# Strassen's seven half-size products in the second MLP matrix of three of four token blocks

## The diff under test

In blocks 1 to 3 the second product is split into 2 by 2: the output channels and the hidden channels of the weight in halves, and the tokens in halves of 256. Seven products of half size (28 groups of 16 matmuls with 256 columns) stand for eight. Five of the seven take sums or differences of weight quarters: VectorE makes them once (20 pieces of 128 x 2048 in bf16, 15 during block 0's `down`, 5 in block 1's `up`), they are stored to memory, and read again in each block into eight buffers that lie where the two unused weight quarters were. Products on sums of `hid` take them from VectorE too. Each finished product is added, gated by plus or minus, to one or two quarters of the residual. Block 0 keeps the plain product, with the order of its output channels and of the weight loads changed. The last block's two token halves end in the sixth and the seventh product.

```diff
+DORD = (0, 4, 1, 5, 2, 6, 3, 7)
+W2L = (0, 1, 4, 5, 2, 6, 3, 7)
+PRODS = ("diag", "top", "bottom", "a22", "right", "a11", "left")
+STREAMED = ("diag", "top", "bottom", "right", "left")
+SUMS_OF = ("diag", "top", "bottom", "right", "left")
...
+    ws_d = nc.dram_tensor("wsum_scr", [20, 128, 16, 128], BF16, kind="Internal").ap()
+    h3_d = nc.dram_tensor("h3_scr", [128, 8, 512], BF16, kind="Internal").ap()
...
+    part = [at("part%d" % i, [128, 16, 128], BF16, R2 + 32 * KB + (8 * (i // 2) + (4 if i % 2 == 0 else 32)) * KB)
+            for i in range(8)]
+    hx = at("hx", [128, 16, 256], BF16, off_h)
+    wsum = [at("wsum%d" % i, [128, 16, 128], BF16, off_h + (24 + 4 * i) * KB) for i in range(2)]
...
+    def group(b, m, j):
+        return 8 + 28 * (b - 1) + 4 * m + j
...
+        def keep_sum(i):
+            j, c = i // 5, i % 5
+            e.wait_ge(v_ws, i + 1)
+            e.dma_start(out=ws_d[4 * STREAMED.index(SUMS_OF[c]) + j], in_=wsum[i % 2][:]).then_inc(d_ws[i % 2], 16)
...
+                e.dma_start(out=h3_d, in_=hT[:, 3, :, :]).then_inc(d_h3s, 16)
...
+                if b == 1:
+                    for i in range(15):
+                        keep_sum(i)
...
+                if b == 1:
+                    for i in range(15, 20):
+                        keep_sum(i)
+                    e.wait_ge(d_ws[0], 176)
+                    e.wait_ge(d_ws[1], 176)
+                    e.dma_start(out=hT[:, 3, :, :], in_=h3_d).then_inc(d_h3r, 16)
...
             e.wait_ge(pe_1, 32 * (b + 1))
...
+                if f == 0 and b < 3:
                     e.wait_ge(a_h2, 8 * b + k + 1)
+                elif f == 0 and k == 0:
+                    e.wait_ge(d_h3r, 32)
...
-        def down(p, j):
-
-            i = 8 * p + j
-            cs = PART[p]
-            if p == 0:
-                e.wait_ge(d_w2[j], 16)
+        def down(i):
...
+        def product(b, m, j):
+            kind = PRODS[m]
+            i = group(b, m, j)
+            e.wait_ge(v_2, i - 2)
+            if kind == "a11":
+                w = w2[:, j, 0:16, :]
+            elif kind == "a22":
+                w = w2[:, 4 + j, 16:32, :]
+            else:
+                n = piece_at(b, m, j)
+                e.wait_ge(d_part[n % 8], 16 * (n // 8 + 2))
+                w = part[n % 8][:]
+            for f in range(16):
+                if kind == "diag":
+                    if j == 0 and f % 4 == 0:
+                        e.wait_ge(v_hx, 5 * (b - 1) + f // 4 + 1)
+                    r = hx[:, f, :]
+                elif kind == "top":
+                    r = hid[:, 16 + f, 256:512]
+                elif kind == "bottom":
+                    r = hid[:, f, 0:256]
+                elif kind == "a22":
+                    if j == 0 and f == 0:
+                        e.wait_ge(v_hd, 3 * (b - 1) + 2)
+                    r = hid[:, 16 + f, 0:256]
+                elif kind == "right":
+                    r = hid[:, 16 + f, 256:512]
+                elif kind == "a11":
+                    if j == 0 and f == 0:
+                        e.wait_ge(v_hx, 5 * b)
+                    r = hx[:, f, :]
+                else:
+                    if j == 0 and f == 0:
+                        e.wait_ge(v_hd, 3 * b)
+                    r = hid[:, f, 256:512]
+                ins = e.matmul(banks[W2B[i % 3]][:, 0:256], lhsT=w[:, f, :], rhs=r, start=f == 0, stop=f == 15)
             ins.then_inc(pe_2, 1)
...
-            for j in range(8):
-                down(b, j)
-        for j in range(8):
-            down(4, j)
-            if j == 1:
-                sum3(3)
+            if b == 0:
+                for i in range(8):
+                    down(i)
+            else:
+                for m in range(7):
+                    for j in range(4):
+                        product(b, m, j)
+                        if b == 3 and m == 5 and j == 1:
+                            sum3(3)
...
+            if i < 2:
+                e.wait_ge(d_x1r[i], 16)
+            e.scalar_tensor_tensor(out=xx[:, j % 4, :], in0=banks[W2B[i % 3]][:], scalar=modL[:, 40 + j:41 + j],
+                                   in1=xx[:, j % 4, :], op0=ALU.mult, op1=ALU.add).then_inc(v_2, 1)
+            if i > 0:
...
+        def add_product(b, m, j):
+            kind = PRODS[m]
+            i = group(b, m, j)
+            t0, t1 = slice(0, 256), slice(256, 512)
+            up_left = (x2a[b], j, t0, False)
+            up_right = (x2a[b], j, t1, False)
+            low_left = (x2b, 4 + j, t0, False)
+            low_right = (x2b, 4 + j, t1, False)
+            uses = {"diag": (up_left, low_right), "top": (up_left[:3] + (True,), up_right),
+                    "bottom": (low_left, low_right[:3] + (True,)), "a22": (up_left, low_left), "right": (up_left,),
+                    "a11": (up_right, low_right), "left": (low_right,)}[kind]
+            e.wait_ge(pe_2, i + 1)
+            if m == 0 and j == 0:
+                e.wait_ge(d_x1r[0], 16 * (b + 1))
+                e.wait_ge(d_x1r[1], 16 * (b + 1))
+            elif m > 0:
+                e.wait_ge(v_2, i - 3)
+            for xx, jj, cs, minus in uses:
+                gate = hv[:, NGT2 + jj:NGT2 + jj + 1] if minus else modL[:, 40 + jj:41 + jj]
+                ins = e.scalar_tensor_tensor(out=xx[:, jj % 4, cs], in0=banks[W2B[i % 3]][:, 0:256], scalar=gate,
+                                             in1=xx[:, jj % 4, cs], op0=ALU.mult, op1=ALU.add)
+            ins.then_inc(v_2, 1)
...
+        def weight_sums(j):
...
+            e.wait_ge(d_w2[j], 16)
+            e.wait_ge(d_w2[4 + j], 16)
+            if j == 0:
+                e.wait_ge(d_h3s, 32)
+            terms = {"diag": (a11, a22, ALU.add), "top": (a11, a12, ALU.add), "bottom": (a21, a22, ALU.add),
+                     "right": (a12, a22, ALU.subtract), "left": (a21, a11, ALU.subtract)}
+            for c in range(5):
+                i = 5 * j + c
+                if i >= 2:
+                    e.wait_ge(d_ws[i % 2], 16 * (i // 2 + 1))
+                p, q, op = terms[SUMS_OF[c]]
+                e.tensor_tensor(out=wsum[i % 2][:], in0=p, in1=q, op=op).then_inc(v_ws, 1)
...
+        def hidden_diag(b, q):
+            if q == 0 and b == 1:
+                e.wait_ge(d_out[0], 16)
+                e.wait_ge(d_out[1], 16)
+            elif q == 0:
+                e.wait_ge(pe_2, group(b - 1, 5, 3) + 1)
+            e.wait_ge(v_1, 32 * b + 16 + 4 * (q + 1))
+            e.tensor_tensor(out=hx[:, 4 * q:4 * q + 4, :], in0=hid[:, 4 * q:4 * q + 4, 0:256],
+                            in1=hid[:, 16 + 4 * q:20 + 4 * q, 256:512], op=ALU.add).then_inc(v_hx, 1)
...
+        def hidden_rest(b, n):
+            q11, q12 = hid[:, 0:16, 0:256], hid[:, 0:16, 256:512]
+            q21, q22 = hid[:, 16:32, 0:256], hid[:, 16:32, 256:512]
+            if n == 0:
+                e.wait_ge(pe_2, group(b, 0, 3) + 1)
+                e.tensor_tensor(out=hx[:], in0=q12, in1=q22, op=ALU.subtract).then_inc(v_hx, 1)
+            elif n == 1:
+                e.wait_ge(pe_2, group(b, 1, 3) + 1)
+                e.wait_ge(v_hx, 5 * b)
+                e.tensor_tensor(out=q22, in0=q21, in1=q22, op=ALU.add).then_inc(v_hd, 1)
+            elif n == 2:
+                e.wait_ge(v_hd, 3 * (b - 1) + 1)
+                e.tensor_tensor(out=q21, in0=q21, in1=q11, op=ALU.subtract).then_inc(v_hd, 1)
+            else:
+                e.tensor_tensor(out=q12, in0=q11, in1=q12, op=ALU.add).then_inc(v_hd, 1)
...
@@ -1432,12 +1590,42 @@
                     normalise2(3, f - 5)
                 if b > 0 and f == 5:
                     final(b - 1, range(8))
-            for j in range(8):
-                residual2(b, j)
-        for j in range(8):
-            residual2(4, j)
-            if 2 <= j < 6:
-                final(3, (2 * j - 4, 2 * j - 3))
+                if b == 1 and f == 7:
+                    weight_sums(3)
+                if b > 0 and f >= 19 and f % 4 == 3:
+                    hidden_diag(b, f // 4 - 4)
+            if b == 0:
+                for i in range(8):
+                    residual2(i)
+                    if i % 2 == 1 and i < 7:
+                        weight_sums(i // 2)
+            else:
+                for m in range(7):
+                    for j in range(4):
+                        add_product(b, m, j)
+                        if m == 0 and j == 3:
+                            hidden_rest(b, 0)
+                        if m == 1 and j == 3:
+                            hidden_rest(b, 1)
+                        if m == 2 and j == 1:
+                            hidden_rest(b, 2)
+                        if m == 3 and j == 0:
+                            hidden_rest(b, 3)
+                        if m == 5 and j > 0 and b < 3:
+                            add3(b, j)
+                        if m == 6 and b < 3:
+                            add3(b, 4 + j)
+                        if b == 3 and m == 4:
```

(116 more changed lines are left out.)

## The program it belongs to

```python
def sq_relu_mlp(h, w1, w2):
    return jnp.square(jax.nn.relu(h @ w1)) @ w2      # h @ w1: 1024 -> 4096, @ w2: 4096 -> 1024
...
x = x + gt2 * sq_relu_mlp(modulate(rms_norm(x, g_mlp[i]), sh2, sc2), w1[i], w2[i])
...
return rms_norm(x, g_final)                          # per sample: 2048 tokens x 1024
```

## Baseline

| What | Before |
|---|---|
| time, median of 3 runs | 1067.65 us (1066.96 to 1076.6) |
| span of the profiled execution, slowest core | 1068.1 us |
| TensorE matmuls busy | 979.3 us (92%) |
| VectorE busy | 550.2 us (52%) |
| ScalarE busy | 496.7 us (47%) |
| share of the chain that ended last: `down` matmuls | 21% |
| share of the chain that ended last: `up` matmuls | 21% |
| memory traffic, mean over the span | 127 GB/s |
| granted TensorE clock, 660 to 1030 us | 1.00 |

### Its profile

One profiled execution on the slowest core, in us unless ns is written; L12 is line 12 of the kernel. 1 busy time (PEld: TensorE's weight loads), 2 busy tenths in 40 slices (PEclk: granted clock), 3 DMA queues, 4 the chain that ended last, 5 costly groups with the idle time before them and its releaser, 6 DMA issues.

```text
span 1068.1 us, 14811 instructions; the slowest of 8 cores (1061.8 to 1068.1 us)
## 1 busy us (share of the span) xinstructions
PE 979.3 (92%) x5070; PEld 470.0 (44%) x5070; DVE 550.2 (52%) x754; ACT 496.7 (47%) x679; POOL 166.1 (16%) x166
## 2 busy tenths in 40 slices
PE   2588798999999889999997999999999999999996
PEld 0234433444444434344443444444444444444685
DVE  5588665677887787634477742124211421223224
ACT  3375464988898898713433453003310331023211
POOL 4101110533552300107314010000000000000000
PEclk9689899999999999999999999999999999999998
DMA  9973012454536323593245989902020102001202
GB/s 227 186 201 76 17 15 41 58 86 70 74 57 97 46 29 46 80 225 136 80 159 101 201 176 161 214 16 79 1 80 1 60 20 79 1 1 79 80 1 80
DMA packets 23098, 91.75 MB, mean 86 GB/s; under 512 B 2545, under 2 KB 7282, under 8 KB 15986
## 3 DMA queue, kind: packets, MB, share of 16 engines
q0 software_dynamic: 12960, 45.09, 27.4%
q1 hardware_dynamic: 10066, 45.71, 12.4%
HBM read 119.11 MB, written 16.78 MB: 127 GB/s over the span
## 4 chain that ended last, share of the span: by engine, by line
PE 77%; DVE 7%; DMA 7%; issue 5%; ACT 2%; POOL 2%; DVEq 0%; SPq 0%; ACTq 0%; POOLq 0%
PE bank L629 21%; PE bank L612 21%; PE bank L529 5%; PE bank L587 5%; PE bank L510 4%; PE bank L557 3%; PE bank L425 3%; DMA wma<-wma 3%; PE bank L495 3%; PE bank L437 2%; PE bank L406 2%; PE bank L574 2%; PE bank L518 2%; DMA xb<-x 1%; DMA wg_s<-wg 1%
## 5 line engine op out<-in xcount | busy, mean ns | idle before, releaser
L629 PE MATMUL bank<-hid,w_s 128*128 128x512 bf16 (+1 forms) x1280 | 222.5, 336 | 0.0
L612 PE MATMUL bank<-hT,w_s 128*128 128x512 bf16 x1024 | 222.3, 379 | 0.0
L629 PEld LDWEIGHTS bank<-hid,w_s 128*128 128x128 bf16 x1280 | 125.2, 98 | 96.7
L612 PEld LDWEIGHTS bank<-hT,w_s 128*128 128x128 bf16 x1024 | 100.2, 98 | 122.2 <-issue 2.3
L910 ACT ACTIVATE hid<-bank 128x512 bf16<-128x512 f32 x128 | 76.4, 597 | 133.3 <-PE bank L612 133.2
L1271 DVE TENSOR_TENSOR hid<-hid 128x512 bf16<-128x512 bf16 x128 | 53.6, 425 | 141.4 <-ACT hid L910 141.3
L1491 POOL TENSOR_SCALAR dg<-identf_s,vecs 128x128 bf16<-128x128 f32 x32 | 74.0, 2323 | 40.2 <-PE bank L437 40.2
L510 PE MATMUL bank<-hT,wg_s 128*128 128x512 bf16 x256 | 61.5, 387 | 4.8 <-ACT g2b L860 3.9
L587 PE MATMUL bank<-mg,wout_s 128*128 128x512 bf16 x256 | 58.2, 387 | 7.0 <-DVE xp L1246 4.4
L557 PE MATMUL bank<-hT,wg_s 128*128 128x512 bf16 x256 | 56.5, 379 | 3.2 <-ACT g L876 1.9
L425 PE MATMUL bank<-hT,wx 128*128 128x512 bf16 x256 | 57.7, 379 | 0.0
(11 more groups left out here) (165 smaller groups left out, 1249.1 us busy)
## 6 DMA issues: line engine op xcount, KB each, us to landing
w_s<-w POOLq DMA_DIRECT2D x16, 1024.0 KB, 29.0
xb<-x SPq DMA_DIRECT2D x8, 1024.0 KB, 12.0
wmb_s<-wmb POOLq DMA_DIRECT2D x16, 512.0 KB, 7.4
xp<-x SPq DMA_DIRECT2D x8, 1024.0 KB, 9.3
x_scr<-xp SPq DMA_DIRECT2D x8, 1024.0 KB, 9.8
wma<-wma POOLq DMA_DIRECT2D x4, 1024.0 KB, 20.4
x2a<-x_scr SPq DMA_DIRECT2D x4, 1024.0 KB, 6.2
x2b<-x_scr SPq DMA_DIRECT2D x4, 1024.0 KB, 8.8
```

The costliest lines, as they stand in the source:

```text
L612: ins = e.matmul(banks[W1B[i % 4]][:], lhsT=w1[:, ff, k, :], rhs=hT[:, b, k, :], start=k == 0, stop=k == 7)
L629: ins = e.matmul(banks[W2B[i % 3]][:, 0:cs.stop - cs.start], lhsT=w2[:, j, f, :], rhs=hid[:, f, cs], start=f == 0, stop=f == 31)
```

## Expected

TensorE was taken to set the end in the MLP, with most of the saving given back in waits: 1067.65 - 19.7 + 8 + 12 + 2 = 1070 us, range 1055 to 1082 us.

## Measured

The edit cost 1.8% of the run time.

The changed kernel took 1089.71 us (median of 4 executions, 1089.28 to 1090.82), 21 us more than the 1068.58 us of the kernel before beside it (median of 4). The ratio of the two is 1.0183, with a 95% interval of 1.0151 to 1.0214, so the kernel became slower. In all comparisons here, executions in which the cores of one die ran at a visibly lower clock are left out.

The account below looks back on a forecast made before the run.

Parts of the forecast that it names:

- The saving of 19.7 us by fewer matmuls: MLP blocks 1 to 3: seven half-size products save 6.3, 6.3 and 7.0 us, 19.7 us if TensorE is fed.
- The sums in block 0, taken as 8 us: Block 0, VectorE: three sets of weight sums, 30 us, delay the last residual additions and block 1's relu; 8 us lost.
- The residual for the first of seven products, taken as 12 us with 2 us for the other waits: Blocks 1 to 3: both residual halves land 6 to 9 us after `up`, three banks last 5.2 us; 12 us.
- The streamed pieces delay the residual: Blocks 1 to 3: streamed pieces share the residual's DMA engines; counted within the 4 us per block, 12 us in all.
- The strongest way to the other side, 1052 us if both waits stay away: VectorE catches up in block 0, residuals land in time: 4 us lost, not 22; faster by over 1% had chance 0.18.
- the sums of `hid` and the fuller end: Blocks 1 to 3: sums of `hid` between products and the fuller tail cost 2 us together.

## Afterwards

### Why the prediction was wrong: the right losses, taken too small

The prediction was 1070 us, no change, with a range up to 1082 us. The kernel took 1089.7 us. The main cause of the slowdown is two delays of TensorE, about equal in weight (11.4 and 12.1 us come back when one of them is mended): with all that goes with them they lose 38.6 us on the slowest core, where the fewer matmuls save 19.7 us. The first is that the weight sums stand in sets of five between block 0's residual additions on VectorE, each set held up by its own stores: 17.8 us lost in block 0's second and block 1's first product on the slowest core. With plain weight quarters stored in place of the sums, these two stages went back to 55.2 and 56.1 us on all eight cores and the kernel to 1078.2 us. With all the sums kept, but twelve of them two at a time in block 0 and eight one by one in block 1's first product, they did so too (1078.3 us). So it is where the sums stand that costs, not their 24 us of work. The second is in the three stages with seven products: they lose 20.8 us there, half of it in waits for the residual, both of whose halves the first product needs at once. With the second half read early, and nothing else changed, the kernel took 1077.6 us, and with both orders mended 1067.5 us.

- **The saving of 19.7 us by fewer matmuls** was right as a sum of work: a matmul of 256 columns still takes 110 ns. But it was the price of a TensorE that is fed, and here it wasn't: on the slowest core the three stages with seven products together took 168.1 us, against 167.0 us before.
- **The sums in block 0, taken as 8 us**, is the first step that failed, in size: they cost 17.8 us on the slowest core, and 13.2 us as a mean of the cores. The mechanism was foreseen: two buffers, a store behind each sum, additions behind the set. But five sums were counted as 10 us, and from the start of a set to the next addition 12.8, 9.7 and 13.5 us passed, 36 us in place of 30 us (695.64 to 708.47, 713.08 to 722.73, 727.34 to 740.86 us). They began only after the second residual half had landed, 24.08 us after its issue. The last additions came at 740.86 and 743.44 us, while TensorE's next stage had begun at 732.2 us and could run 7 us ahead. That gave waits of 6.00 and 6.71 us, and slower matmuls behind them. By an estimate from these times, sets of 10 us would have cost about 9 us, the 6 us by which the sets were longer came on top, and the slower matmuls behind the second wait make the other 2.7 us. Two waits for a store in block 0 lasted 5.76 and 6.15 us, where the prediction had 3.1 us and the median store landed in 3.4 us; these two make nearly all of the 6 us, and why they were slow was not isolated. The Trainium skill's page "DMA: Bandwidth & Descriptors" ("Anatomy of one DMA", for the GpSimd path) gives a transfer about 2 us that no size removes, and the rest at 436 GB/s, for 512 KB an estimate of 3.2 us; the stores here, on SyncE's queue, landed in 3.4 us in the median, so the trace agrees in the median.
- **The residual for the first of seven products, taken as 12 us with 2 us for the other waits**, was right in its mechanism and is the second step that failed in size: reading the second half early, and nothing else, took the kernel to 1077.6 us, 12.1 us less. The whole loss of the three stages on the slowest core is 20.8 us in place of 14 us (19.7 us saved in matmuls, 1.1 us longer in fact). Some 10.2 us are the waits for the residual, 4.6 us the waits for the sums of `hid` and for the norm's sums, and most of the rest matmuls at a lower clock.
- **The streamed pieces delay the residual**, which the prediction counted into the 12 us, did not show in this kernel: with the 60 reads left out the residual landed after 5.3 and 8.3 us in place of 5.4 and 8.1 us (medians) and the time stayed within the noise (ratio to the kernel before 1.0175 against 1.0183). Only after both orders had been mended did the reads cost something: without them the MLP took 5.3 us less (449.7 to 444.4 us, mean of the cores), nearly all in block 1, where they also had delayed another read of 1 MB until it went out just ahead of the residual's.
- **The clock behind a wait** was not in the prediction at all. After the wait of 6.71 us the granted clock was 0.57 for 6 us (mostly the lower level, 1.2 GHz), and then 1.00. In blocks 2 and 3, 80 matmuls behind waits of 3.08 and 3.75 us took 10.57 and 11.52 us, with a granted clock of 0.72 and 0.54 in the 6 us behind the wait. In block 1 they took 8.91 us at a clock of 1.00, so the two together cost 4.3 us more. In block 0 and block 1's first product, 5.1 of the 17.8 us are not idle time but nearly all slower work behind the two waits. The page "TensorE: Matmul & The Clock Gate" of the Trainium skill ("Part 1: The HAM clock gate") says that the array is held at 1.2 GHz when it has been idle and let up to 2.4 GHz when it is busy; the trace agrees, 16 matmuls took 3.57 us behind the wait of 3.75 us and 1.91 us where the clock was full, though behind the wait of 3.32 us in block 1 it stayed full.
- **The strongest way to the other side, 1052 us if both waits stay away**, was right in its direction, but not reached: with sums spread and the residual read early the kernel took 1067.5 us, and without the reads as well 1061.4 us, with the MLP 12.0 us shorter than before. TensorE then waited for the residual 1.04 us at most in a block, and the three stages still took 154.3 us as a mean against 167.0 us, 12.7 of the 19.7 us saved. So the other 7.0 us go to what the prediction took as 2 us, the sums of `hid` and the fuller end, and to the residual's remaining waits.

What stays open: in the two kernels that mended block 0 alone (plain quarters stored, or the sums spread), the waits for the residual in blocks 1 to 3 became longer on some cores (up to 58.8 us for block 2's stage). That the cores then read at nearer times is possible, but was not tried.

### What to carry to other kernels

When a change cuts TensorE's work, list what becomes a condition for its next group, and price each by when the data lands, not by how busy the engine or queue is. Here 24 us of VectorE work were free in ones and twos and cost 17.8 us on the slowest core in sets of five, because a set waits for its own stores while additions that empty the banks stand behind it. The read of the residual's second half, which lands after 8 us, was in time when a block's fifth group of 6.9 us needed it, and late when the first group of 1.75 us does: issue early whatever has a free place to land.

### What the runs showed of the hardware

Short waits cost more than their length, and not always the same. In the changed kernel's slowest core a wait of 3.32 us left the next 80 matmuls at 8.91 us, one of 3.08 us made them 10.57 us and one of 3.75 us 11.52 us. A wait of 2.41 us left the next 16 matmuls at 1.91 us on one core of the changed kernel, and made them 3.36 us on a core of the kernel without the reads of pieces. And in the changed kernel 31.5 MB of added reads on a core (60 of 512 KB) did not delay the residual's two reads of 1 MB in the median: 5.4 and 8.1 us with them, 5.3 and 8.3 us without. With both orders mended, the read of the first half took 8.9 us in the median with these reads and 5.1 us without (slowest cores).
